# First block's low halves moved from GpSimd to VectorE and reordered; ScalarE's activation of a narrow block placed one high half later

**Profile.** The page is one execution under the profiler, slowest core; times in us unless marked ns, Lnnn a source line. Parts: engine busy times, 40 slices in busy tenths (PEclk is TensorE's granted clock), DMA queues, the critical chain, the costliest instruction groups (busy, mean ns, idle before and its releaser), DMA issues.

```text
span 1698.3 us, 20244 instructions
## 1 busy us (share of the span) xinstructions
PE 1493.6 (88%) x6871; PEld 1158.3 (68%) x6871; DVE 1355.4 (80%) x986; ACT 1071.1 (63%) x793; POOL 582.5 (34%) x256
## 2 busy tenths in 40 slices
PE   7999999976998998989989898998989889878861
PEld 6997778864776676766767666676766667656651
DVE  3225545569888999899998989999899998989977
ACT  5234444353667767677676777767677676777752
POOL 0000000114112364443735435364443734563440
PEclk9999999997999999999999999999999999988875
DMA  7321213354899999999999998999999999988855
GB/s 229 100 90 60 74 51 125 108 223 174 302 365 336 381 359 368 375 359 364 340 382 356 372 355 334 378 349 375 360 352 356 345 379 351 365 338 333 338 191 209
DMA packets 100714, 492.55 MB, mean 290 GB/s; under 512 B 13473, under 2 KB 37537, under 8 KB 48385
## 3 DMA queue, kind: packets, MB, share of 16 engines
q1 hardware_dynamic: 91792, 471.13, 73.0%
q0 software_dynamic: 8880, 20.86, 3.5%
HBM read 484.86 MB, written 17.56 MB: 296 GB/s over the span
## 4 chain that ended last, share of the span: by engine, by line
PE 43%; DVE 23%; issue 19%; ACT 12%; DMA 3%; ACTq 1%; DVEq 0%; SPq 0%
PE ps L1372 11%; PE ps L1373 11%; PE ps L1374 11%; DVE wlo L1264 10%; ACT whi L837 9%; DVE gu L1230 2%; PE ps L1601 2%; DMA raw<-in_w_gate_up 2%; PE ps L1564 1%; PE ps L1594 1%; DVE yb L1255 1%; DVE hid L1248 1%; PE ps L1447 1%; PE ps L1595 1%; DVE hid L1245 1%
## 5 line engine op out<-in xcount | busy, mean ns | idle before, releaser
L1264 DVE TENSOR_TENSOR wlo<-raw,whi 128x2048 fp32r<-128x2048 f32 x400 | 901.0, 2280 | 106.1 <-ACT whi L837 105.8
L837 ACT ACTIVATE whi<-raw 128x2048 fp32r<-128x2048 f32 x400 | 745.7, 1907 | 49.8 <-PE ps L1374 43.2
L1594 PE MATMUL ps<-whi,xth 128*128 128x512 f32 x576 | 248.5, 431 | 83.9 <-DVE wlo L1264 53.4
L532 POOL COPY cur_y<-yidx 64x1 int32 (+3 forms) x34 | 115.9, 3408 | 428.1 <-DVE yb L1255 285.5
L1372 PE MATMUL ps<-whi,xth 128*128 128x512 f32 x512 | 210.5, 411 | 38.1 <-DVE xtl L1209 20.2
L1595 PE MATMUL ps<-wlo,xth 128*128 128x512 f32 x576 | 233.1, 405 | 0.0
L1594 PEld LDWEIGHTS ps<-whi,xth 128*128 128x128 f32 x576 | 112.3, 195 | 158.8 <-DVE wlo L1264 103.1
L1373 PE MATMUL ps<-wlo,xth 128*128 128x512 f32 x512 | 204.7, 400 | 0.0
L1374 PE MATMUL ps<-whi,xtl 128*128 128x512 f32 x512 | 204.2, 399 | 0.0
L535 POOL DMA_INDIRECT y_dram<-yb,cur_y x34 | 182.1, 5355 | 28.1 <-POOL cur_y L532 28.1
L541 POOL CAST nseld<-selt 64x64 fp32r x18 | 155.2, 8623 | 0.1
(11 more groups left out here) (320 smaller groups left out, 2399.8 us busy)
## 6 DMA issues: line engine op xcount, KB each, us to landing
raw<-in_w_gate_up SPq DMA_DIRECT2D x272, 1024.0 KB, 6.8
raw<-in_w_down SPq DMA_DIRECT2D x136, 1024.0 KB, 5.6
raw<-in_w_in SPq DMA_DIRECT2D x18, 1024.0 KB, 5.0
raw<-y_dram SPq DMA_DIRECT2D x8, 1024.0 KB, 8.8
raw<-in_w_mix_out SPq DMA_DIRECT2D x4, 1024.0 KB, 4.9
x_in<-in_x SPq DMA_DIRECT2D x4, 512.0 KB, 5.2
raw<-in_w_attn_out SPq DMA_DIRECT2D x2, 1024.0 KB, 5.1
raw<-in_w_sgu_out SPq DMA_DIRECT2D x2, 1024.0 KB, 5.0
```

The source lines that it names most:

```text
L532: nc.gpsimd.tensor_copy(cur_y[0:rows], yidx[0:rows, bass.ds(b, 1)]).then_inc(idx_copied, 1)
L837: nc.scalar.activation(whi_b[j % SPLIT_B][:], raw_b[s_raw][:], ACT.Copy).then_inc(high_made, 1)
L1264: nc.vector.tensor_tensor(wlo_b[j % SPLIT_B][:], raw_b[j % RAW_B][:], whi_b[j % SPLIT_B][:].bitcast(F32), ALU.subtract).then_inc(low_made, 1)
L1594: nc.tensor.matmul(out_ap, hi, mov[0], start=first, stop=False)
```

**Old kernel.**

- time, median of 3 runs: 1701.23 us (1700.41 to 1702.65)
- the profiled execution: time, span: 1700.03 us, 1698.3 us
- TensorE (PE) busy: 1493.6 us, 88%
- VectorE (DVE) busy: 1355.4 us, 80%
- ScalarE (ACT) busy: 1071.1 us, 63%
- GpSimd (POOL) busy: 582.5 us, 34%
- low half in the loop, L1264, x400: mean 2280 ns, VectorE idle before them 106.1 us, most of it until a high half of L837
- high half in the loop, L837, x400: mean 1907 ns
- chain that ended last: PE 43%, DVE 23%, issue 19%, ACT 12%

**Task.**

```python
def expert_block(args):
    e, xb = args
    hid = clamped_swiglu(xb @ w_gate_up[e] + b_gate_up[e])   # 32 experts, 1024 x 2048
    return hid @ w_down[e] + b_down[e]                        # 1024 x 1024
...
logits = (xt @ w_router + b_router)          # top 4 of 32 experts for each token
top_val, top_idx = lax.top_k(logits, EXPERT_TOPK)
top_w = jax.nn.softmax(top_val, axis=-1)
y_rows = lax.map(expert_block, (block_expert, x_rows)).reshape(n_rows, d)
out = jax.ops.segment_sum(y_rows * row_w[:, None], row_tok, num_segments=n_tok)
```

**Modification.**

1. GpSimd makes no low half any more. VectorE makes all eight of the first block: number 0 behind the last residual addition instead of before it, number 1 behind the tables of experts, 2 and 3 behind the low half of the tokens (before the routing table's work), 4 to 7 behind that work. TensorE's routing table product comes after piece 3 instead of piece 4.
2. In a narrow block ScalarE's `gated` stands one high half later: behind the high half of the next block's piece 1 instead of before it.
3. The loops of SyncE are unrolled as the others' are (blocks 2, 3, 4 alone, then pairs), and a `Step` record computes the semaphore counts. Code for pieces that are not split is added, but `WHOLE` is empty, so every piece is split and none of that code emits an instruction.

```diff
-POOL_FIRST = (1, 2, 4)
-POOL_LOW = ()
+WHOLE = {}
+Step = namedtuple("Step", "s now before past after done slot")
...
# GpSimd
-            first_pool_low(1)
             pool.wait_ge(first_ready, 1)
...
-            first_pool_low(2)
-            first_pool_low(4)
...
# ScalarE
-            def block_step(s, now, before_, past, after):
+            def block_step(step):
 
+                s = step.s
                 for j in range(PER_E):
-                    ahead(s, j + 2)
+                    ahead(step, j + 2)
                     if j == 4:
-                        hidden_high(s - 1, before_)
+                        if whole(step) and step.before:
+                            whole_hidden(s - 1)
+                        hidden_high(s - 1, step.before)
                     if j == 8:
-                        if not now:
-                            fold(s, past)
-                        tokens_high(s + 1, after)
-                    if j == 10:
-                        gated(s, now)
-                rows(s - 1, before_, now)
+                        if not step.now:
+                            fold(s, step.past)
+                        if whole(following(step)) and step.after:
+                            whole_tokens(s + 1)
+                        tokens_high(s + 1, step.after)
+                    if j == (10 if step.now else 11):
+                        gated(s, step.now)
+                rows(s - 1, step.before, step.now)
...
# VectorE
             weighted(0)
             weighted(1)
+            residual(3, 1)
             first_low(0)
-            residual(3, 1)
...
             nc.vector.tensor_copy(n_extra[:], ps[:, 6, 164:165]).then_inc(tables_ready, 1)
-            first_low(3)
+            first_low(1)
...
                                     xth[:, half:KD, :].bitcast(F32), ALU.subtract).then_inc(xtl_made, 1)
+            first_low(2)
+            first_low(3)
...
-            for m in dve_first[2:]:
+            for m in range(4, GU_P):
                 first_low(m)
...
# TensorE
-                wait_first_low(pe, j)
+                pe.wait_ge(low_made, M0 + j + 1)
                 gate_up_piece(j, j % SPLIT_B, True)
-                if j == 4:
+                if j == 3:
                     routing_table()
...
# SyncE
-            with sp.Fori(2, nb) as e:
...
+            for s in (2, 3, 4):
+                block_step(static_step(s))
+            with sp.Fori(0, PAIRS) as i:
+                for step in loop_pair(i):
+                    block_step(step)
```

More of the change, by code:

```diff
@@ L1 @@
+from collections import namedtuple
 from contextlib import ExitStack
@@ L345, in wide, with whole @@
             return b <= 2 or (b < 29 and b % 2 == 0)
[L347 to L353, removed]
-            else:
[L355 to L360, removed]
-            else:
-                eng.wait_ge(low_made, (s - 1) * len(dve_steps) + (M0 + len(dve_first) + dve_steps.index(j) + 1))
+        def whole(step):
+            return WHOLE.get((step.now, step.before), ())
@@ new lines, in split_pieces, with static_step, later, loop_pair @@
+        def split_pieces(step):
+            return [j for j in range(PER_E) if j not in whole(step)]
+        def static_step(s):
+            done = sum(PER_E - len(WHOLE.get((wide(b), wide(b - 1)), ())) for b in range(1, s))
+            return Step(s, wide(s), wide(s - 1), wide(s - 2) if s >= 2 else None, wide(s + 1), done, done % SPLIT_B)
+        def later(step, more, s):
+            return step._replace(s=s, done=more + step.done)
+        def loop_pair(i):
+            return later(static_step(5), i * (static_step(7).done - static_step(5).done), i * 2 + 5), \
+                later(static_step(6), i * (static_step(8).done - static_step(6).done), i * 2 + 6)
@@ new lines, in build, with end_step, following, prior @@
+        END = static_step(31)
+        def end_step(e):
+            return END._replace(s=e, done=e * PER_E + (END.done - 31 * PER_E))
+        def following(step):
+            n = len(split_pieces(step))
+            return Step(step.s + 1, step.after, step.now, step.before, None, step.done + n, (step.slot + n) % SPLIT_B)
+        def prior(step):
+            if isinstance(step.s, int) and step.s == 1:
+                return [j - PER_E for j in range(PER_E)]
+            return [j - PER_E for j in range(PER_E) if j not in WHOLE.get((step.before, step.past), ())]
@@ new lines, in split_slot, with split_count, wait_low, wait_raw_free @@
+        def split_slot(step, j):
+            return (step.slot + split_pieces(step).index(j)) % SPLIT_B
+        def split_count(step, j):
+            return step.done + (M0 + GU_P + split_pieces(step).index(j) + 1)
+        def wait_low(eng, step, j):
+            if j < 0:
+                eng.wait_ge(low_made, step.done + (M0 + GU_P - (len(prior(step)) - 1 - prior(step).index(j))))
+            else:
+                eng.wait_ge(low_made, split_count(step, j))
+        def wait_raw_free(eng, step, j):
+            if j in whole(step) or j < 0 and j not in prior(step):
+                eng.wait_ge(piece_used, stream(step.s, j) + 1)
+            else:
+                wait_low(eng, step, j)
@@ L364, in stream, with wait_landed @@
+        def wait_landed(eng, s, j):
+            turns = mix_turns[j % RAW_B] + 16 * (j // RAW_B + 2)
+            eng.wait_ge(raw_landed[j % RAW_B], (s - 1) * (16 * PER_E // RAW_B) + turns)
+        mix_turns = [16 * len([i for i in range(N_MIX) if i % RAW_A == s]) if s < RAW_A else 0 for s in range(EARLY)]
         def stream(s, j):
@@ L411, in _, with load @@
                 sp.dma_start(raw_b[m][:], expert_source(0, m)).then_inc(raw_landed[m], 16)
[L413 to L418, removed]
+            def load(step, j, expert):
+                wait_raw_free(sp, step, j - RAW_B)
                 sp.dma_start(raw_b[j % RAW_B][:], expert_source(expert, j)).then_inc(raw_landed[j % RAW_B], 16)
@@ L425, in _ @@
                 if j < RAW_B:
-                    wait_first_low(sp, j)
+                    sp.wait_ge(low_made, M0 + j + 1)
                     sp.dma_start(raw_b[j][:], expert_source(second, j)).then_inc(raw_landed[j], 16)
                 else:
-                    load(1, j, second if j < GU_P else 0)
-            with sp.Fori(2, nb) as e:
-                past = sp.value_load(expert_of[0:1, bass.ds(e - 1, 1)], min_val=0, max_val=E - 1)
-                now = sp.value_load(expert_of[0:1, bass.ds(e, 1)], min_val=0, max_val=E - 1)
+                    load(static_step(1), j, second if j < GU_P else 0)
+            def block_step(step):
+                past = sp.value_load(expert_of[0:1, bass.ds(step.s - 1, 1)], min_val=0, max_val=E - 1)
+                now = sp.value_load(expert_of[0:1, bass.ds(step.s, 1)], min_val=0, max_val=E - 1)
                 for j in range(PER_E):
-                    load(e, j, now if j < GU_P else past)
+                    load(step, j, now if j < GU_P else past)
+            for s in (2, 3, 4):
[3 more added lines that the diff above has]
+                    block_step(step)
+            for s in (29, 30):
+                block_step(static_step(s))
+            with sp.Fori(31, nb) as e:
+                block_step(end_step(e))
+            final = end_step(nb)
             last = sp.value_load(expert_of[0:1, bass.ds(nb - 1, 1)], min_val=0, max_val=E - 1)
             for i in range(4):
-                wait_low(sp, nb - 1, i + RAW_B)
+                wait_raw_free(sp, final, i - RAW_B)
                 sp.dma_start(raw_b[i][:], expert_source(last, GU_P + i)).then_inc(raw_landed[i], 16)
@@ L445, in _ @@
                 if 2 <= i < RAW_B:
[L446 removed]
+                    wait_low(sp, final, i - 2)
                 elif i >= RAW_B:
@@ L601, in put, with block_step @@
                 scatter(b, copies, rows)
-            def block_step(s, past_wide, before_, next_wide, after_wide):
-                if past_wide is not None:
+            def block_step(step, next_wide):
+                s = step.s
+                if step.past is not None:
                     past = pool.value_load(expert_of[0:1, bass.ds(s - 1, 1)], min_val=0, max_val=E - 1)
[L607 to L610, removed]
+                    put(s - 2, s * 2 + 1, rows_of(step.past))
+                    select(sel_d, past, seld_made, step.before)
                 after = pool.value_load(expert_of[0:1, bass.ds(s + 1, 1)], min_val=0, max_val=E - 1)
                 pool.wait_ge(gu_done, s + 1)
-                select(sel_h, after, selh_made, next_wide)
+                select(sel_h, after, selh_made, step.after)
                 pool.wait_ge(x_turned, s + 2)
                 pool.wait_ge(x_landed, s * 16 + 32)
-                gather(s + 2, s * 2 + 2, rows_of(after_wide))
-            def static_step(s):
-                block_step(s, wide(s - 2) if s >= 2 else None, wide(s - 1), wide(s + 1), wide(s + 2))
+                gather(s + 2, s * 2 + 2, rows_of(next_wide))
             for s in (1, 2, 3, 4):
```

(159 more changed lines are left out.)

25 lines of the change are left out of this document (7 added, 18 removed).

**After the run.** Run time went down by 1.7%.

The kernel after the change takes 1672.88 us (median of 4, 1667.76 to 1674.67), against 1700.82 us before; the ratio is 0.9829, with a 95% interval of 0.9806 to 0.9852. That is 28 us less. The profiled execution has a span of 1673.0 us, 25.3 us less than the one of before; it is the longest of the four.

A forecast was written before the change was run, and what follows sets the result against it. The prediction took VectorE and TensorE to set the expert loop's pace (busy 66.47 and 65.77 of 73 us). From 1701.2 it took 29 for narrow blocks and 7 for the first block, giving 1665; it predicted 1666 us, range 1655 to 1684.

The forecast's parts named there:

- 1.6 us for each of 18 narrow blocks: End of a narrow block: of VectorE's 2.28 us of waiting about 1.6 go; 18 narrow blocks give 29 us.
- TensorE takes the pieces as they come: Expert loop: TensorE follows the earlier pieces, so the narrow blocks' 29 us are counted in full.
- three long VectorE instructions in the routing: Routing: GpSimd's low halves hold up VectorE instructions of 2.99, 5.25 and 5.66 us; without them the first two take 0.2.
- The tables of experts came 7.9 us earlier: Routing: without GpSimd's halves the tables of experts come 7.9 us earlier, the first block's product about 7.
- the first block 7 us: First block: 7 us less, with two more low halves (4.4 us) paid by the third stall (4.5 us).
- the fourth low half, piece 4: First block: VectorE's low half of piece 4 costs little, since the table work ends earlier.
- The strongest case against: Loop and first block: DMA engines hold the pairs, 29 us return, three low halves (6.8 us) unpaid: 1708 us; slower 0.04.
- two terms at nothing: Routing and SyncE: moving the residual addition gives nothing; the longer SyncE program is free, its loads wait on low halves.
- The forecast of 36 us: Whole kernel: the gain forecast, 29 us from the narrow blocks and 7 us from the first block.

**Why the prediction was near in sum, and which of its terms were off.**

The main cause of the shorter time is the place of ScalarE's activation at the end of a narrow block. With that one line moved and nothing else, the kernel took 1673.62 us against 1701.01 us for the kernel before, 27.4 us less; the whole change gave 28. (The first block's change alone gave 5.3, and the two parts don't add up to 28; point 2 has the reason.) The high half of the next block's piece 1 is now made while ScalarE would wait for VectorE's clamps, and VectorE, which had waited 1.87 and 0.41 us for the next two high halves, waits 0.57 us.

1. The prediction took 1.6 us for each of 18 narrow blocks, 29 us in all. The mechanism was right. The size per block was too small: where nothing interferes a step from narrow to wide falls from 38.58 to 36.80 us and one between narrow blocks from 37.57 to 35.79, which is 1.78 us each, or 32 us for 18, where 29 were forecast.

2. It said that TensorE takes the pieces as they come and counted every block in full. This step failed. In the profiled execution seven of the 13 turns to a wide block gave back 0.36 us instead of 1.78. At those turns TensorE had been idle for 1.36 us, waiting for the low half of the block's tokens, and the granted clock then fell, to a mean of 0.73 in a stretch of 5 us, with products 0.43 us apart instead of 0.23 for about 3.4 us. The kernel before had such falls too, at four turns (0.68 in one stretch), but its step stayed at 38.6 us, since TensorE otherwise waited 1.1 us for the next low half and 0.26 us for a later one, and these waits took up the loss. Once they were gone, a fall cost 1.43 us. The proof is the run in which five unused products fill the idle time: no step of 38.2 us was left and the kernel took 1663.05 us, 9.8 us less than the changed kernel, where 7 x 1.43 = 10.0 was to be had. The same products in the kernel before removed its falls as well and gave a ratio of 1.0001 (0.9991 to 1.0011). The Trainium skill, in "TensorE: Matmul & The Clock Gate", section "A second HAM failure mode: psum-queue depth-cycling", tells of a kernel whose short, frequent pauses between groups of products made the clock go back and forth; the trace here agrees in that a short pause can do it, one of 1.36 us in a block. Falls also explain why both changes together measured no better than the moved activation alone (1672.88 and 1673.62 us): the profiled executions had seven falls and four, and with the products in both kernels, which leaves neither with a fall, they differ by 5.3 us. Why the clock fell at seven turns of 13 that look alike, and at four with the activation moved alone, these runs don't say, and falls were counted in one execution of each kernel.

3. It read three long VectorE instructions in the routing (2.99, 5.25 and 5.66 us) as held up by GpSimd, and this held. Without GpSimd's work they took 0.17, 0.15 and 1.22 us. With GpSimd's two earlier subtractions put back as copies that nobody reads, the first two took 2.44 and 5.25 us again and ended within 0.05 us of GpSimd's instruction. The third was not put back by a run, but the trace of the kernel before shows both directions there (VectorE, then GpSimd):

```profile
403.35 2.28 DVE L1177 TENSOR_TENSOR hot_s<-rslot,iota_s 128x2048 bf16<-128x2048 f32 x1
405.56 5.66 DVE L1180 TENSOR_TENSOR hot_v<-hot_b,kcol 128x1024 bf16<-128x1024 f32 x1
...
404.86 5.28 POOL L559 TENSOR_TENSOR wlo<-raw,whi 128x2048 fp32r<-128x2048 f32 x1 [13.21 <-ACT whi L739]
```

GpSimd's subtraction begins while VectorE's first instruction still has 0.77 us to go, and takes 5.28 us where its other two took 4.5; VectorE's next one ends 1.08 us behind it, about its own length of 1.22. The tables of experts came 7.9 us earlier, as forecast, counted from the logits (21.7 us behind them before, 13.8 after). The Trainium skill says in "SBUF — State Buffer", section "SBUF: two separate sides", that VectorE and GpSimd take a shared pair of ports as an exclusive lock for a whole instruction, and that a VectorE instruction with two operands in SBUF needs it against a GpSimd instruction that reads SBUF; the three held here all have two such operands, and the trace agrees.

4. It gave the first block 7 us. The first product did come 6.4 us earlier (24.8 us behind the logits before, 18.4 after), but the block's end, the gate instruction, only 4.4 us (57.2 and 52.8). The term that was too small is the price of the fourth low half, piece 4, said to cost little. TensorE now stops after piece 3 instead of piece 4; the restart behind its wait is 8.3 us earlier, but four pieces are left instead of three, and from restart to gate 15.1 us pass instead of 11.2. TensorE waits for nothing in that stretch, so it is its own work: the 12 products of piece 4, 0.23 us apart, are 2.7 us. The rest is again the clock: both kernels run on the lower level behind that pause, but now the products stay 0.43 us apart for 5.1 us (clock 0.50 in the first 6 us), before for 3.0. That piece 4 is the price is read from these traces; no run moved it alone. In time, the first block's change was worth about 5 us: 5.3 alone (1695.73 us), and 5.3 on top of the moved activation with the idle time filled (1668.39 less 1663.05).

5. The strongest case against, that the loads would hold the pace, didn't come true. The DMA engines went from a share of 0.94 to as much as 0.98 in a stretch of one pair of blocks, yet from 750 to 1400 us ScalarE waited for a load only twice, 2.2 us in total.

6. It put two terms at nothing, the new place of a residual addition and SyncE's longer program, and the traces bear that out. With the last residual addition at either place, 17.4 us pass from the third one to the logits. And with the activation moved, the steps of the loop are the same with SyncE's old and its unrolled loops: 34.0, 36.8 or 38.2, and 35.8 us.

The forecast of 36 us was about the right size for a kernel without falls of the clock: with the products in place the kernel is 38 us faster than before. The falls took about 10 of them. That the forecast of 1666 us came within 7 us of the 1672.88 measured is partly luck: the blocks' gain was forecast 3 us too small and the first block's about 2 us too large, which nearly cancels, and only the falls, which were not foreseen, are left to see in the sum.

**What to carry to other kernels.**

In an in-order engine that shares work with another, look at what stands behind an instruction with a long idle time before it: if it needs nothing of what the engine waits for, one place earlier can be free. When a change takes the last wait of TensorE behind a pause, a fall of its clock there can start to cost (here from nothing to 1.43 us): compare the steps one by one, as two values where one is expected point to it, and try filling the pause. And where a short VectorE instruction takes microseconds, look at what GpSimd does beside it.

**What was not expected of the hardware.**

A pause of 1.36 us between two stretches of dense products was enough for the granted clock to fall at some turns, and five products of 128x512 (1.43 us) in the pause kept it up at all 13 turns to a wide block, in each of the three kernels that had them. A VectorE addition of 32x1, 0.15 us by itself, took 5.25 us and ended with a GpSimd subtraction of 4.50 us. It began 0.73 us ahead of that subtraction's row, while GpSimd issued an indirect DMA (1.10 us); what held it in those 0.73 us isn't shown.
